# Last block of a three-block model: first softmax step of each attention moved ahead of a projection, pooling split over two steps, gate work one index round earlier

**Profiler page.** How to read it: one execution, slowest core, us unless ns; L and a number is a source line. 1 busy time by engine, 2 the same in 40 slices (tenths; PEclk the granted TensorE clock), 3 DMA queues, 4 the chain that set the end, 5 groups by cost and what they waited for, 6 DMA issues and landing times.

```text
span 2427.9 us, 28041 instructions
## 1 busy us (share of the span) xinstructions
PE 2272.4 (94%) x10192; PEld 1763.4 (73%) x10192; DVE 1257.0 (52%) x1956; ACT 895.2 (37%) x1475; POOL 369.3 (15%) x231
## 2 busy tenths in 40 slices
PE   7879799999999999899999988999989887999998
PEld 5646588888776766688888776558768665888886
DVE  4466554244374444553343564258479678444344
ACT  3444443233244444342242443322443243332333
POOL 0000420000330001500002510124023264000001
PEclk9999999999999999999999999879999998999999
DMA  6012123333233322233333223113212132323322
GB/s 164 15 37 63 57 85 97 104 95 96 78 88 81 103 79 61 64 101 113 87 95 104 86 80 93 35 44 108 83 54 57 48 91 61 102 80 108 91 76 72
DMA packets 360224, 196.43 MB, mean 81 GB/s; under 512 B 12575, under 2 KB 355372, under 8 KB 360124
## 3 DMA queue, kind: packets, MB, share of 16 engines
q1 hardware_dynamic: 360124, 195.10, 28.1%
HBM read 192.93 MB, written 2.14 MB: 80 GB/s over the span
## 4 chain that ended last, share of the span: by engine, by line
PE 79%; DVE 12%; ACT 4%; issue 3%; SPq 1%; DMA 0%; POOL 0%; DVEq 0%; ACTq 0%; POOLq 0%
PE PB L394 21%; PE PB L396 21%; PE PB L395 21%; PE PB L495 2%; PE PB L1314 2%; PE PB L476 2%; PE PB L1316 2%; PE PB L1315 2%; PE PB L522 1%; DVE WL L364 1%; PE PB L1342 1%; DVE ATT L2737 1%; ACT WH L358 1%; DVE XX L2728 1%; DVE PR L600 1%
## 5 line engine op out<-in xcount | busy, mean ns | idle before, releaser
L394 PE MATMUL PB<-XH,WH 128*128 128x512 f32 (+1 forms) x1344 | 538.5, 401 | 44.4 <-DVE XL L788 23.3
L395 PE MATMUL PB<-XL,WH 128*128 128x512 f32 (+1 forms) x1344 | 531.6, 396 | 0.0
L396 PE MATMUL PB<-XH,WL 128*128 128x512 f32 (+1 forms) x1344 | 530.9, 395 | 0.0
L358 ACT ACTIVATE WH<-RAW 128x1024 fp32r<-128x1024 f32 (+2 forms) x367 | 369.6, 1010 | 397.4 <-PE PB L396 368.0
L374 DVE TENSOR_TENSOR WL<-RAW,WH 128x1024 fp32r<-128x1024 f32 x192 | 252.6, 1316 | 186.7 <-ACT WH L358 177.0
L394 PEld LDWEIGHTS PB<-XH,WH 128*128 128x128 f32 (+1 forms) x1344 | 257.1, 191 | 106.0 <-issue 48.3
L396 PEld LDWEIGHTS PB<-XH,WL 128*128 128x128 f32 (+1 forms) x1344 | 256.6, 191 | 56.4 <-issue 0.8
L395 PEld LDWEIGHTS PB<-XL,WH 128*128 128x128 f32 (+1 forms) x1344 | 256.8, 191 | 53.3 <-issue 0.8
L364 DVE TENSOR_TENSOR WL<-RAW,WH 128x1024 fp32r<-128x1024 f32 (+3 forms) x135 | 168.6, 1251 | 153.9 <-ACT WH L358 153.6
L396 PE MATMUL PB<-HH,WL 128*128 128x512 f32 x512 | 199.2, 389 | 0.0
L394 PE MATMUL PB<-HH,WH 128*128 128x512 f32 x512 | 199.2, 389 | 0.0
(11 more groups left out here) (504 smaller groups left out, 3534.3 us busy)
## 6 DMA issues: line engine op xcount, KB each, us to landing
RAW<-in_w_up SPq DMA_DIRECT2D x64, 512.0 KB, 4.1
RAW<-in_w_down SPq DMA_DIRECT2D x64, 512.0 KB, 3.8
RAW<-in_w_ffn_gate_up SPq DMA_DIRECT2D x44, 512.0 KB, 3.7
RAW<-in_w_gate SPq DMA_DIRECT2D x32, 512.0 KB, 3.9
RAW<-in_od_w_in SPq DMA_DIRECT2D x24, 512.0 KB, 6.4
RAW<-in_w_in SPq DMA_DIRECT2D x24, 512.0 KB, 3.9
RAW<-in_ple_w_gate SPq DMA_DIRECT2D x16, 512.0 KB, 3.9
RAW<-in_w_ffn_down SPq DMA_DIRECT2D x16, 512.0 KB, 3.8
```

Source lines behind the costliest of these rows:

```text
L358: act.activation(WH[:, s, 0:nb], RAW[:, s, 0:nb], ACT.Copy).then_inc(hi_done[s], 1)
L394: pe.matmul(PB[b][0:m, 0:n], WH[:, s, k, 0:m], rh[:, kk, :], start=kk == 0, stop=False)
L395: pe.matmul(PB[b][0:m, 0:n], WH[:, s, k, 0:m], rl[:, kk, :], start=False, stop=False)
L396: x = pe.matmul(PB[b][0:m, 0:n], WL[:, s, k, 0:m], rh[:, kk, :], start=False, stop=kk == last)
```

**Timings so far.**

- time, median of 3: 2430.73 us (2430.47 to 2431.83)
- profiled execution: 2429.74 us, span 2427.9 us
- mean granted TensorE clock: 0.963
- TensorE busy: 2272.4 us (94% of the span)
- VectorE, ScalarE, GpSimd busy: 1257.0, 895.2, 369.3 us
- DMA, mean: 81 GB/s
- chain that ended last: TensorE 79%, VectorE 12%, ScalarE 4%, issue 3%

**Reference program.**

```python
u = rms_norm(h, norm_mix_pre)
z = u @ w_in                       # 512 tokens x 1024, float32
(hq, hf, hi, hg, pz, sq, sk, sv, iq, ik, iw, mq) = split(z)
y_a = hgrn2_mixer(hq, hf, hi, hg, lb, hgrn_norm)
y_b = pool_mixer(pz, pool_w, pool_scale)     # trailing means over 2, 4, 8, 16 tokens, minus the token
y_c = dsa_mixer(sq, sk, sv, iq, ik, iw)      # index scores, top 128 keys, softmax attention
mk, mv = split(rms_norm(mem, norm_mem) @ w_mem_kv)
y_m = mem_attention(mq, mk, mv)              # dense attention to 256 memory tokens
merged = sum(sigmoid(u @ w_gate[b]) * (y @ w_branch[b]) for b, y in enumerate((y_a, y_b, y_c, y_m)))
h = h + rms_norm(merged @ w_out, norm_mix_post)
# then a gated feed-forward layer

def dsa_mixer(q, k, v, iq, ik, iw):          # per block of 128 queries
    score = sum_h(relu(iq_h @ ik.T / 8) * iw_h * 8 ** -0.5)
    keep the 128 admissible keys of largest score, softmax over them, times v
```

**Modification.**

- `act_attend` and `dve_attend` get the slot `start`, behind the first maximum and the first exponentials, as `pe_attend` has it. In the memory attention it takes what belongs to the projection tile that TensorE already ran there. In the sparse attention TensorE now runs the first of the 12 tiles there, and its steps take 11 parts of tiles each in place of 12.
- The pooling's VectorE instructions move from ahead of the memory attention into its steps 0 and 1.
- The loads of the pooling tables are issued behind five weight tiles in place of three; TensorE's wait for them moves to where they are read.
- The transposes of the memory values (`turn("mv", ...)`) come behind the first two projections, and their evacuation with them.
- In the index rounds ScalarE's gate work comes after rounds 8 and 17 (before: 9 and 18), VectorE's merges after 9 and 18 (before: 10 and 19).

```diff
--- before.py
+++ after.py
@@ -628,10 +628,12 @@
             oh, ol = out_parts(kind)
             done(dve.tensor_tensor(ol[:, tile], PB[6][:], oh[:, tile].bitcast(F32), ALU.subtract), "o_lo", gp)
 
-        def act_attend(act, kinds, n_pairs, between=nothing):
+        def act_attend(act, kinds, n_pairs, between=nothing, start=None):
             steps = steps_of(kinds, n_pairs)
             for e in range(2):
                 act_exp(act, *steps[0], e)
+            if start:
+                start()
             for c, (kind, g, qb) in enumerate(steps):
                 if qb == 0 and c:
                     act_out(act, *steps[c - 1][:2])
@@ -642,9 +644,11 @@
                 between(c)
             act_out(act, *steps[-1][:2])
 
-        def dve_attend(dve, kinds, n_pairs, between=nothing):
+        def dve_attend(dve, kinds, n_pairs, between=nothing, start=None):
             steps = steps_of(kinds, n_pairs)
             dve_max(dve, *steps[0])
+            if start:
+                start()
             for c, (kind, g, qb) in enumerate(steps):
                 dve_normalise(dve, kind, g, qb)
                 if c + 1 < len(steps):
@@ -942,13 +946,13 @@
                         gate_load(2 * i)
                         branch_load(i)
                         gate_load(2 * i + 1)
-                for c in first[:3]:
+                for c in first[:5]:
                     loadn(W[:, :, c:c + P], 8, P)
                 sp.wait_ge(sem["rn"], cnt.value("rn", ("mixpre", DT - 1)))
                 sp.dma_start(CNT[:], t["tab_b"][:, C_CNT:C_CNT + 2 * T].rearrange("p (a n) -> p a n", a=2)).then_inc(sem["pw_in"], 16)
                 for j in range(2):
                     sp.dma_start(PW[:, j], t["pool_w_2"][0, 2 * j:2 * j + 2].rearrange("e c d -> (e c) d")).then_inc(sem["pw_in"], 16)
-                for c in first[3:]:
+                for c in first[5:]:
                     loadn(W[:, :, c:c + P], 8, P)
                 gate_loads(3)
                 gate_loads(1)
@@ -1255,11 +1259,10 @@
                 mem_kv(3)
                 evac_of(pe, M_MQ - 2)
                 evac_of(pe, M_MQ - 1)
+                lin_pair(XH, XL, lambda k: wait(pe, "r_lo", ("mixpre", k)))
                 turn("mv", MVT, 4)
-                lin_pair(XH, XL, lambda k: wait(pe, "r_lo", ("mixpre", k)))
                 for c in range(2):
                     lin1(8, XH, XL)
-                pe.wait_ge(sem["pw_in"], 48)
 
                 def pool_out(j):
                     def go():
@@ -1267,6 +1270,7 @@
                             r = slice(e * 64, e * 64 + 64)
                             x = pe.matmul(PB[7][r], PW[r, j], PO[r, j], start=True, stop=True)
                         return x
+                    pe.wait_ge(sem["pw_in"], 48)
                     pe.wait_ge(sem["pooled"], cnt.value("pooled", j))
                     pe_misc(pe, ("pw", j), go)
 
@@ -1359,13 +1363,17 @@
                         yield
                 tiles = hgrn_tiles()
 
+                def dsa_start():
+                    for _ in range(8):
+                        next(tiles)
+
                 def dsa_between(c):
-                    for _ in range(12):
+                    for _ in range(11):
                         next(tiles)
                 pe.wait_ge(sem["topk"], cnt.value("topk", "mask"))
                 pe.wait_ge(sem["misc_free"], cnt.value("misc_free", "svt"))
                 pe.wait_ge(sem["ixr"], cnt.value("ixr", 23))
-                pe_attend(pe, ("dsa",), 2, dsa_between)
+                pe_attend(pe, ("dsa",), 2, dsa_between, dsa_start)
 
                 pe.wait_ge(sem["tabb_in"], 32)
                 pe.wait_ge(sem["ptev"], cnt.value("ptev", 159))
@@ -1910,7 +1918,6 @@
                     copy_out(MQ[:, c], scale=-0.125)
                 for c in range(2):
                     copy_out(PZ[:, c, 16:528])
-                copy_out(IQ[:, 0])
 
                 def mem_between(c):
                     if c < 3:
@@ -1928,7 +1935,7 @@
                     if c in (5, 6):
                         act.wait_ge(sem["pooled"], cnt.value("pooled", 1))
                         copy_out(SQ_[:, c - 5], scale=-0.125)
-                act_attend(act, ("mem",), 2, mem_between)
+                act_attend(act, ("mem",), 2, mem_between, lambda: copy_out(IQ[:, 0]))
 
                 def gate_act(br, o):
 
@@ -1949,8 +1956,8 @@
                     act.wait_ge(sem["ix"], cnt.value("ix", r))
                     wait(act, *(("ixs", r - 2) if r >= 2 else ("ptrans", 143)))
                     done(act.activation(PR[:, r % 2, 0:w], PB[2 + r % 2][:, 0:w], ACT.Relu, scale=0.125), "ixr", r)
-                    if r in (9, 18):
-                        gate_act(3, r // 9 - 1)
+                    if r in (8, 17):
+                        gate_act(3, r // 8 - 1)
                 for o in range(2, DT):
                     gate_act(3, o)
                 for o in range(DT):
@@ -1968,7 +1975,7 @@
 
                 def dsa_between(c):
                     for k in range(12):
-                        if (8 * k + 7) // 12 != c:
+                        if (8 * k + 10) // 11 - 1 != c:
                             continue
                         if k < 8:
                             copy_out(ACC[:, k])
@@ -1993,7 +2000,7 @@
                     if c == 7:
                         hgrn_logs(14)
                 act.preload_act_table_set(LN_TABLE)
-                act_attend(act, ("dsa",), 2, dsa_between)
+                act_attend(act, ("dsa",), 2, dsa_between, lambda: copy_out(ACC[:, 0]))
 
                 def level_exp(lv):
                     act.wait_ge(sem["hg_d"], cnt.value("hg_d", (lv, 1)))
@@ -2506,28 +2513,30 @@
                         done(dve.tensor_tensor(XL[:, j - 1], ACC[:, j - 1], XH[:, j - 1].bitcast(F32), ALU.subtract), "r_lo", ("mixpre", j - 1))
                     if j in (0, 1):
                         mem_scaled(MVT[:, j * NMEM:(j + 1) * NMEM])
-                    if j == 4:
-                        dve.wait_ge(sem["misc"], cnt.value("misc", "mv"))
-                        turned = PB[7][:].rearrange("p (c j n) -> p c j n", c=2, n=P)
-                        dve.tensor_copy(MV[:, :, 0:P], turned[:, 0])
-                        done(dve.tensor_copy(MV[:, :, P:2 * P], turned[:, 1]), "misc_free", "mv")
-                for c in range(4):
+                for c in range(2):
                     skip()
-
-                evac_of(dve, M_MQ + 3)
-                evac_of(dve, M_MQ + 2)
-                dve.wait_ge(sem["zeroed"], cnt.value("zeroed", "pz"))
-                dve.wait_ge(sem["pw_in"], 48)
-                link(dve.tensor_tensor(PA[:, :, 1:528], PZ[:, :, 1:528], PZ[:, :, 0:527], ALU.add))
-                link(dve.tensor_tensor(PBf[:, :, 3:528], PA[:, :, 3:528], PA[:, :, 1:526], ALU.add))
+                dve.wait_ge(sem["misc"], cnt.value("misc", "mv"))
+                turned = PB[7][:].rearrange("p (c j n) -> p c j n", c=2, n=P)
+                dve.tensor_copy(MV[:, :, 0:P], turned[:, 0])
+                done(dve.tensor_copy(MV[:, :, P:2 * P], turned[:, 1]), "misc_free", "mv")
+                for c in range(2):
+                    skip()
+
                 lo, up = slice(0, 64), slice(64, 128)
-                dve.tensor_tensor(PO[lo, 0], PA[lo, 0, 16:528], CNT[lo, 0], ALU.mult)
-                dve.tensor_tensor(PO[up, 0], PBf[up, 0, 16:528], CNT[up, 0], ALU.mult)
-                link(dve.tensor_tensor(PA[:, 1, 7:528], PBf[:, 1, 7:528], PBf[:, 1, 3:524], ALU.add))
-                link(dve.tensor_tensor(PBf[:, 1, 15:528], PA[:, 1, 15:528], PA[:, 1, 7:520], ALU.add))
-                dve.tensor_tensor(PO[lo, 1], PA[lo, 1, 16:528], CNT[lo, 1], ALU.mult)
-                link(dve.tensor_tensor(PO[up, 1], PBf[up, 1, 16:528], CNT[up, 1], ALU.mult))
-                for j in range(2):
+
+                def pool_means(j):
+                    if j == 0:
+                        evac_of(dve, M_MQ + 3)
+                        evac_of(dve, M_MQ + 2)
+                        dve.wait_ge(sem["zeroed"], cnt.value("zeroed", "pz"))
+                        dve.wait_ge(sem["pw_in"], 48)
+                        link(dve.tensor_tensor(PA[:, :, 1:528], PZ[:, :, 1:528], PZ[:, :, 0:527], ALU.add))
+                        link(dve.tensor_tensor(PBf[:, :, 3:528], PA[:, :, 3:528], PA[:, :, 1:526], ALU.add))
+                    else:
+                        link(dve.tensor_tensor(PA[:, 1, 7:528], PBf[:, 1, 7:528], PBf[:, 1, 3:524], ALU.add))
+                        link(dve.tensor_tensor(PBf[:, 1, 15:528], PA[:, 1, 15:528], PA[:, 1, 7:520], ALU.add))
+                    dve.tensor_tensor(PO[lo, j], PA[lo, j, 16:528], CNT[lo, j], ALU.mult)
+                    link(dve.tensor_tensor(PO[up, j], PBf[up, j, 16:528], CNT[up, j], ALU.mult))
                     done(dve.tensor_tensor(PO[:, j], PO[:, j], PZ[:, j, 16:528], ALU.subtract), "pooled", j)
                 blocks = PB[7][:].rearrange("p (j n) -> p j n", n=P)
 
@@ -2536,6 +2545,8 @@
```

(9 more changed lines are left out.)

**Estimate beforehand.** The prediction took the kernel as bound by TensorE nearly everywhere. About 8 us from the two attentions and about 28 us from the index rounds summed to 36 us, giving 2395 us, range 2387 to 2423.

**Effect.** Run time went down by 1.6%.

| | before | after |
|---|---|---|
| time, median of 4 | 2431.07 us (2430.47 to 2431.83) | 2391.26 us (2390.64 to 2391.92) |
| ratio, 95% interval | | 0.9836 [0.9819, 0.9853] |
| span of the profiled execution | 2427.9 us | 2389.0 us |
| mean granted TensorE clock | 0.963 | 0.977 |
| TensorE busy | 2272.4 us | 2240.0 us |

The kernel is faster by 39.8 us. TensorE has the same matmuls to do; 32.4 of the 38.9 us of span are less busy time for the same work, and that is the clock (busy time times granted clock is about 2188 us in both).

What follows compares the result with a forecast made beforehand.

Steps and rivals of the forecast that it cites:

- the gate one round earlier leaves a wait of about 1 us, and the clock holds: Index rounds: the tanh starts 2.4 us earlier, about 1 us of TensorE's wait is left, and the rounds keep 2.4 GHz.
- 50 us at half clock become 25, and with two waits 28 us are gained: Index rounds: 50 us become about 25; with 2.4 us and a later 1.2 us wait, about 28 us gained.
- the 1.2 us: Index rounds: a later wait of TensorE, 1.2 us, counted as gained within the 28 us.
- the two attentions give about 8 us: Memory and sparse attention: filled waits and clock refill, less new pooling and sparse-step waits, with MQ's wait, give about 8 us.
- the 3 us for refilling the clock: Both attentions: refilling the clock after the waits for the first exponential cost some 3 us more, which goes too.
- the 1 us charged to the shorter sparse steps: Sparse attention: 1 us taken back from the gain for the shorter steps.
- The waits of 5.2 and 1.4 us: Memory attention's 5.2 us wait for the first exponential, and the 1.4 us wait for MQ, both counted as gains.
- 3.5 forecast: Memory attention's first two steps: pooling ahead of the next normalisation takes back 3.5 us in new waits.
- the 3.3 us for the exponential: Sparse attention: second score matmul's 3.3 us wait for the first exponential, to be covered by a projection tile of 24 matmuls.
- The side that was not taken: Slower kernel, about 2436 us, chance 0.03: clock falls in rounds, pooling and sparse VectorE chain hold TensorE 10 us or more.

**Why the sum came out near, and which terms were mis-sized.**

**The main cause is the clock of the index rounds.** Before the change TensorE waited 3.43 us for one tanh in round 9; then the granted clock fell from 1.00 (2.4 GHz) to 0.50 (1.2 GHz) and stayed there to the end of the rounds. After it the wait is 1.01 us and the clock is 1.00 throughout, and the stretch from the first to the last index matmul falls from 66.83 to 42.13 us: 24.7 of the 39.8 us gained. The gate work moved by one round, with nothing else of the change, took the kernel from 2427.74 to 2405.56 us on the same chip. With the whole change but that part it took 2415.48 us. With the gate late again and the wait filled with matmuls whose result nobody reads, it took 2395.62 us at a clock of 1.00: what made the clock fall was TensorE's idle time, not the gate's place.

**Step: the gate one round earlier leaves a wait of about 1 us, and the clock holds.** Both came true: the wait is 1.01 us, and in all four traces that have it the rounds run at 1.00 throughout. But the ground for the second half was thin, and luck had a part in it. It was one wait of 1.43 us earlier in the trace, with 1.00 around it. Other traces have a wait of 1.41 us with 0.66 behind it (sparse attention in its old order, its first wait filled with matmuls) and one of 1.18 us with 0.50 soon behind it (the gate put back), so a short wait doesn't always leave the clock alone. The Trainium skill, "TensorE: Matmul & The Clock Gate", section "Part 1: The HAM clock gate", says that the gate sets the array's rate by how busy it has been recently, with 1.2 and 2.4 GHz as its two rates. On the fall in the rounds the traces agree (0.50 behind the idle 3.43 us, 1.00 where they were filled). On the stay the measurement differs: TensorE was busy by the records for 48.82 of 50 us and the clock did not rise.

**Step: 50 us at half clock become 25, and with two waits 28 us are gained.** The mechanism was right, the size too large. The rounds gave 24.7 us: 21.1 of shorter busy time (62.22 to 41.12) and 3.6 of shorter waits (3.43 and 1.18 us became 1.01). The waits came as forecast; the halving was mis-sized. One of the widest rounds took 3.58 us at 0.50 and takes 1.95 at 1.00, which is more than half; and half of the 1.2 us was counted twice, as the 50 us held that wait. The last 2.5 of the 50 us lay in the top-k selection, whose start had run at half clock too and gave nothing: TensorE now comes to its first merge sooner than VectorE does, and a new wait of 3.42 us takes the gain back, so that the selection takes 96.79 us (96.73 before).

**Step: the two attentions give about 8 us.** Too small: 12.7 us came. The terms that were mis-sized are the 3 us for refilling the clock and the 1 us charged to the shorter sparse steps. The memory attention gave 4.3 us (some 4.6 forecast, if the 3 us are shared equally): from a point ahead of the change to the first index matmul the trace before has 145.89 us and the trace after 141.56. No run put this part back by itself, but all six traces that have it take 141.5 to 141.6 us, and the two that don't 145.9 and 146.1. The waits of 5.2 and 1.4 us are gone. The pooling took back 3.2 us behind the first transposes (3.5 forecast), most of it in a new wait of 2.67 us for the normalisation. Behind that wait the clock fell again, to 0.79 from 1482 to 1490 us, so that of the clock's share hardly any came (0.35 us of busy time).

The sparse attention gave 8.4 us where the sum had some 4. Of them 3.8 are waits: the 3.3 us for the exponential are gone, and the waits for the normalisation, which were to grow by 1 us in the shorter steps, fell from 3.9 to 3.1 us. The other 4.6 us are faster matmuls (96.89 to 92.27 us busy, clock 0.95 to 1.00), and these are not all the change's. With this part alone put back, the stretch had 3.3 us of wait for the exponential, 1.2 us of further waits for the normalisation and 2.0 us of slower matmuls, and the kernel took 2398.89 us. In the old order the stretch took 107.83, 106.99 and 105.94 us in three traces; in the new order 99.42 and 99.40 us, but 100.94 and 102.10 us in the two kernels with the gate put back, once with the wait unfilled and once with the later run of matmuls. The idle time hardly differs among traces of one order (10.9 to 11.7 us old, 7.1 to 7.2 us new); the busy time does, since the clock falls behind the same waits in one trace and not in another. So the waits are worth some 4 us, and how much clock comes on top varies from trace to trace; the pair compared here is near the widest.

So the sum came near in part by luck: the rounds gave 3.3 us less than the 28 forecast and the stretches behind the sparse attention lost 0.8, but the attentions gave 4.7 more than 8, most of it clock in the sparse one, and 2.3 are drift ahead of the change. Together that is 38.9 us of span where 36 were forecast.

**The side that was not taken:** a slower kernel needed the clock to fall in the rounds all the same, and VectorE's pooling and sparse steps to hold TensorE for 10 us or more. The clock held, and the waits for VectorE (2.67 and 2.82 us) are together under a quarter of what the rounds gave.

**What to carry to other kernels.**

Price a wait of TensorE by the clock column behind it, not by its own length: here 3.43 us cost some 21 more, since the stretch behind it did not get its clock back. Look for the instruction that ends such a wait, and see whether its engine could start it earlier in its own program order; moving it by one round was enough, and filling the gap with useless matmuls did nearly as much (19.9 us). Before adding up gains, look which engine stands next behind TensorE in each stretch: VectorE's selection took back what the clock gave there. And look at the clock behind one wait in more than one trace before calling it the effect of a change.

**What was not expected of the hardware.**

- In the kernel before, the index rounds ran for 50 us at 0.50 with TensorE busy for 48.82 of them. Elsewhere in the same trace the clock was back at 1.00 within some 6 us of a like wait (3.27 us, to 1708.15; 0.57 from 1710 to 1714 us, 1.00 from 1714). The rounds mix matmuls of 64 rows with those of 128; the other stretch has 128 rows in nearly all. A run of 20 matmuls of 128 rows brought the clock of the rounds from 0.61 to 1.00, and they kept it to their end. That the 64 rows are what kept it low was not tested by itself and stays open.
- The same wait doesn't always have the same clock behind it. In the kernel after, TensorE idled 3.42 us for the merge in the top-k selection, and the clock was 1.00 in it and behind it. Five other kernels have this wait, as long and behind the same matmuls: in three of them the clock stayed at 1.00, in two it was 0.60 in the 4.3 us behind it. The wait of 3.43 us in the rounds brought the clock down in each of the three kernels that had it unfilled. What decides was not tested. The windows of the idle time and of what follows it, first in the kernel after, then in the kernel with the gate work alone:

```profile
1586.00:1589.70 3.70, 0.30 (x2) 0.00 (x0) 3.63 (x11) 0.60 (x1) 0.00 (x0) 1.00 0.01 3
1589.70:1594.00 4.30, 4.29 (x19) 3.54 (x20) 4.23 (x12) 2.01 (x2) 1.39 (x1) 1.00 0.00 0
...
1589.80:1593.50 3.70, 0.29 (x2) 0.00 (x0) 3.63 (x11) 0.60 (x1) 0.00 (x0) 1.00 0.02 6
1593.50:1597.80 4.30, 4.29 (x12) 3.39 (x13) 4.23 (x12) 1.91 (x2) 0.78 (x1) 0.60 0.00 0
```

- Behind shorter waits it was low too, in some traces. The wait of 1.41 us in the sparse attention's old order left it at 1.00 in three traces; in the fourth, with the first wait filled, it was 0.66 behind it. With the gate put back, the clock of the rounds came up to 1.00 for some 3 us and was at 0.50 again behind the wait of 1.18 us. The windows behind the 1.41 us, and ahead of the 1.18 us and soon behind it:

```profile
1734.00:1739.00 5.00, 4.97 (x16) 3.89 (x17) 2.85 (x7) 2.83 (x7) 0.00 (x0) 0.66 0.01 3
...
1582.00:1584.00 2.00, 0.91 (x2) 0.08 (x1) 0.43 (x1) 1.06 (x3) 0.00 (x0) 1.00 0.00 0
1586.00:1588.00 2.00, 2.00 (x4) 0.83 (x3) 0.72 (x2) 0.60 (x1) 1.40 (x1) 0.50 0.00 0
```
